# Tiled S5 products and a new order of rotation, rotary pass and output products in a hybrid decoder trunk

### What does this kernel compute?

```python
for layer in range(2):                      # x: 1 x 256 x 1024, float32
    xn = rms_norm(h, norm1_g[layer])
    qa, ka, va, qr, kr, vr, gr, us = split(xn @ w_in[layer])
    ya = mixer_dilated(qa, ka, va, ...)     # 4 heads of 64, rms norm + rotary, dilated windows, softmax
    yr = mixer_retention(qr, kr, vr, gr, ...)  # rotary, decay masks, group norm, silu gate
    yc = mixer_ssm(us, ...)                 # S5, 16 groups of 16 channels, 64 complex states
    h = h + concat([ya, yr, yc]) @ w_out[layer]
    xn2 = rms_norm(h, norm2_g[layer])
    h = h + (swiglu if layer == 0 else moe_swiglu_top2_of_8)(xn2)

def mixer_ssm(u, ...):
    x = einsum('bsgc,gpc->bsgp', u, bbar)               # complex
    h = associative_scan(h[s] = abar * h[s-1] + x[s])   # complex, over the sequence
    y = real(einsum('gcp,bsgp->bsgc', c, h)) + d_skip * u
    z = gelu(y)
    return z * sigmoid(z @ glu_w + glu_b)
```

### What was edited?

The kernel products (`Bb1`, `V`) write four 32-partition strips of one PSUM bank, no longer two banks in turn. The swap products are dropped: VectorE reads one half of the partitions and writes the other. The first and second rotation stand next to each other, ahead of the rotary pass on QR/KR, which now comes after the score reductions. The output products take `U` and `Hs` as the stationary operand and `Mt` and `V` as the moving one, in four strips of 32 partitions, and stand ahead of the turns of QR and KR. Their result has chunks on the partitions, so gelu's output is written to the scratch in runs of 16 channels, by four DMAs and not eight, read back as token rows (`zk`) and turned by TensorE into `zT`. The add of the skip weights moves from GpSimd to VectorE and the eight copies that build `Mt` from GpSimd's queue to SyncE's, ahead of the first output-weight tile.

```diff
+        zk = take("zk", 2, 256)
...
+        y_rows = lambda j: scr_y.rearrange("(t k) (q j c) -> j k q t c", k=NCH, j=4, c=GC)[j]
+        y_part = lambda j: G[NCH * j:NCH * (j + 1), :, :].rearrange("p a b -> p (a b)").rearrange(
+            "p (q t c) -> p q t c", q=4, c=GC)
...
+                    if k == 10:
+                        sp.wait_ge(K_ready, l + 1)
+                        for t in range(CH):
+                            sp.dma_start(Mt[GC * t:GC * (t + 1), :, CH - 1 - t:CH, :],
+                                         Kall[0:GC, :, 0:t + 1, :]).then_inc(toep_in, 16)
...
                 sp.wait_ge(gelu_ready, l + 1)
-                for t in range(1, CH, 2):
-                    dst = scr_y.rearrange("(g c) (s k) -> s c g k", c=GC, k=NCH)[t]
-                    sp.dma_start(dst, G[GC * t:GC * (t + 1), :, :]).then_inc(y_out_sp, 16)
+                for j in range(1, 4, 2):
+                    sp.dma_start(y_rows(j), y_part(j)).then_inc(y_out_sp, 16)
...
-                pool.wait_ge(K_raw, 4 * (l + 1))
-                g.tensor_tensor(Kall[0:GC, :, 0, :], Kall[0:GC, :, 0, :], R(l, "dskip", GROUPS, GC)[0:GC],
-                                ALU.add).then_inc(K_ready, 1)
-                pool.wait_ge(K_ready, l + 1)
-
-                for s in range(CH):
-                    pool.dma_start(Mt[GC * s:GC * (s + 1), :, CH - 1 - s:CH, :],
-                                   Kall[0:GC, :, 0:s + 1, :]).then_inc(toep_in, 16)
-
                 pool.wait_ge(gelu_ready, l + 1)
-                ysb = G
-                for t in range(0, CH, 2):
-                    dst = scr_y.rearrange("(g c) (s k) -> s c g k", c=GC, k=NCH)[t]
-                    pool.dma_start(dst, ysb[GC * t:GC * (t + 1), :, :]).then_inc(y_out, 16)
-                pool.wait_ge(y_out, 8 * CH * (l + 1))
-                pool.wait_ge(y_out_sp, 8 * CH * (l + 1))
-                pool.dma_start(zT.rearrange("p f s k -> p f (s k)"),
+                for j in range(0, 4, 2):
+                    pool.dma_start(y_rows(j), y_part(j)).then_inc(y_out, 16)
+                pool.wait_ge(y_out, 4 * CH * (l + 1))
+                pool.wait_ge(y_out_sp, 4 * CH * (l + 1))
+                pool.dma_start(zk,
                                scr_y.rearrange("(f p) n -> p f n", p=P)).then_inc(z_in, 16)
...
-                                 PB[6 + q % 2][0:GC, :], ACT.Copy).then_inc(K_raw, 1)
+                                 PB[7][32 * q:32 * q + GC, :], ACT.Copy).then_inc(K_raw, 1)
...
+                act.wait_ge(y_ps, l + 1)
+                s.activation(G.rearrange("p a b -> p (a b)"), PB[7], ACT.Gelu_apprx_tanh).then_inc(gelu_ready, 1)
+
                 for q in range(2):
                     act.wait_ge(qkT_ps, 4 * l + 2 + q + 1)
                     s.activation(qkT[:, 4 + 2 * q:6 + 2 * q, :].rearrange("p a b -> p (a b)"), PB[4 + q],
                                  ACT.Copy).then_inc(qkT_ready, 1)
 
-                act.wait_ge(y_ps, l + 1)
-                s.activation(G.rearrange("p a b -> p (a b)"), PB[7], ACT.Gelu_apprx_tanh).then_inc(gelu_ready, 1)
-
                 for hh in range(HEADS):
                     act.wait_ge(pT_ps, 4 * l + hh + 1)
                     s.activation(PT[:, hh, :], PB[2 + hh % 2][:, 0:384], ACT.Copy).then_inc(PT_ready, 1)
 
+                act.wait_ge(zT_ps, l + 1)
...
+                s.activation(zT.rearrange("p f a b -> p (f a b)"), PB[3], ACT.Copy).then_inc(zT_ready, 1)
...
+                def k_skip():
+                    dve.wait_ge(K_raw, 4 * (l + 1))
+                    v.tensor_tensor(Kall[0:GC, :, 0, :], Kall[0:GC, :, 0, :], R(l, "dskip", GROUPS, GC)[0:GC],
+                                    ALU.add).then_inc(K_ready, 1)
+
                 if l == 0:
                     low_l(BASE[l] + 8)
                     low_l(BASE[l] + 9)
+                    k_skip()
                 dve.wait_ge(rq_ready, l + 1)
                 rs = st[:, 32:48].rearrange("p (t h) -> p t h", t=NT)
                 for t in range(NT):
                 if l:
                     low_l(BASE[l] + 6)
                     low_l(BASE[l] + 7)
+                    k_skip()
 
                 flat = lambda w: w.rearrange("p a b -> p (a b)")
                 dve.wait_ge(x_ps, l + 1)
-                v.tensor_copy(flat(xsb), PB[6]).then_inc(x_sb, 1)
-                dve.wait_ge(x_sb, l + 1)
                 dve.wait_ge(rot_ready, l + 1)
-                lk.add(v.tensor_tensor(flat(t1), flat(xsb), flat(cosT), ALU.mult))
+                lk.add(v.tensor_tensor(flat(t1), PB[6], flat(cosT), ALU.mult))
+                for lo, to in ((0, 64), (64, 0)):
+                    lk.add(v.tensor_tensor(flat(t2)[to:to + 64], PB[6][lo:lo + 64], flat(sinT)[lo:lo + 64], ALU.mult))
                 if l:
                     low_l(BASE[l] + 8)
-                dve.wait_ge(perm_ps, 2 * l + 1)
-                lk.add(v.tensor_tensor(flat(t2), PB[7], flat(sinT), ALU.mult))
                 lk.wait()
-                lk.link(v.tensor_tensor(flat(t1), flat(t1), flat(t2), ALU.add))
+                lk.link(v.tensor_tensor(flat(t1), flat(t1), flat(t2), ALU.subtract))
                 if l:
-                    dve.wait_ge(y_out, 8 * CH * l)
-                    dve.wait_ge(y_out_sp, 8 * CH * l)
+                    dve.wait_ge(y_out, 4 * CH * l)
+                    dve.wait_ge(y_out_sp, 4 * CH * l)
                 v.tensor_tensor_scan(flat(G), flat(mg), flat(t1), 0.0, ALU.mult, ALU.add).then_inc(scan_ready, 1)
                 dve.wait_ge(scan_ready, l + 1)
+
+                lk.add(v.tensor_tensor(flat(t1), flat(G), flat(cosT), ALU.mult))
+                for lo, to in ((0, 64), (64, 0)):
+                    lk.add(v.tensor_tensor(flat(t2)[to:to + 64], flat(G)[lo:lo + 64], flat(sinT)[lo:lo + 64], ALU.mult))
                 if l:
                     low_l(BASE[l] + 9)
-
-                dve.wait_ge(proj_ready, PR + 8)
-                rope(QR, 32, C("cosR", NT, 32), C("sinR", NT, 32),
-                     [xs[:, 0, 256 * k:256 * k + 256] for k in range(4)], qr_ready, 4 * l)
-
-                lk.add(v.tensor_tensor(flat(t1), flat(G), flat(cosT), ALU.mult))
-                low_l(BASE[l] + 10)
-                dve.wait_ge(perm_ps, 2 * l + 2)
-                lk.add(v.tensor_tensor(flat(t2), PB[6], flat(sinT), ALU.mult))
                 lk.wait()
-                v.tensor_tensor(Hs[:, :, 1:NCH + 1], t1, t2, ALU.subtract).then_inc(hs_ready, 1)
+                v.tensor_tensor(Hs[:, :, 1:NCH + 1], t1, t2, ALU.add).then_inc(hs_ready, 1)
 
                 for hh in range(HEADS):
                     dve.wait_ge(s_ps, 4 * l + hh + 1)
                 lk.add(v.tensor_reduce(st[:, 84:88], E[:, :, 128:384], AX_X, ALU.max))
                 lk.wait()
                 v.tensor_scalar(st[:, 88:96], st[:, 80:88], -1.0, None, ALU.mult).then_inc(negm_ready, 1)
+
+                dve.wait_ge(proj_ready, PR + 8)
+                rope(QR, 32, C("cosR", NT, 32), C("sinR", NT, 32),
+                     [xs[:, 0, 256 * k:256 * k + 256] for k in range(4)], qr_ready, 4 * l)
+                low_l(BASE[l] + 10)
...
-                for q in range(4):
-                    if q < 2:
-                        pe.wait_ge(prepT_ev, 4 * l + 3 + q)
-                    else:
-                        pe.wait_ge(K_raw, 4 * l + q - 1)
-                    for k in range(4):
+
+                pe.wait_ge(prepT_ev, 4 * l + 4)
+                for k in range(4):
+                    for q in range(4):
                         gq = 4 * q + k
-                        last = m(PB[6 + q % 2][0:GC, 128 * k:128 * k + 128], Bb1[:, gq, :],
+                        last = m(PB[7][32 * q:32 * q + GC, 128 * k:128 * k + 128], Bb1[:, gq, :],
                                  V[:, gq, 0:CH, :].rearrange("p a b -> p (a b)"), start=True, stop=True)
-                    last.then_inc(prepT_ps, 1)
+                last.then_inc(prepT_ps, 4)
 
                 pe.wait_ge(u_in, 16 * CH * (l + 1))
-                pe.wait_ge(K_raw, 4 * l + 3)
                 for gq in range(GROUPS):
                     last = m(PB[6][:, NCH * gq:NCH * (gq + 1)], Wl[:, gq, :], U[:, gq, :],
                              start=True, stop=True)
                     pe.wait_ge(proj_ready, PR + 4)
                     block_of(l, 3, 4, [0])
 
-                pe.wait_ge(x_sb, l + 1)
-                pe.wait_ge(K_raw, 4 * l + 4)
-                m(PB[7], C("swap"), xsb.rearrange("p a b -> p (a b)"), start=True, stop=True).then_inc(perm_ps, 1)
-
                 def turn_qk(c0, bank):
                     for c in range(2):
                         for t in range(NT):
                 turn_qk(QC + 256, 3)
                 if l:
                     block_of(l, 3, 4)
-                pe.wait_ge(scan_ready, l + 1)
-                m(PB[6], C("swap"), G.rearrange("p a b -> p (a b)"), start=True, stop=True).then_inc(perm_ps, 1)
-
                 pe.wait_ge(proj_ready, PR + 12)
                 pe.wait_ge(qkT_ready, 4 * l + 2)
```

(46 more changed lines are left out.)

### What does the profiler show before the change?

One profiled execution on the slowest core, in us unless ns is written; L12 is line 12 of the kernel. 1 busy time (PEld: TensorE's weight loads), 2 busy tenths in 40 slices (PEclk: granted clock), 3 DMA queues, 4 the chain that ended last, 5 costly groups with the idle time before them and its releaser, 6 DMA issues.

```text
span 1476.6 us, 19664 instructions
## 1 busy us (share of the span) xinstructions
PE 1409.7 (95%) x7119; PEld 1192.2 (81%) x7119; DVE 1175.4 (80%) x1040; ACT 951.0 (64%) x839; POOL 157.9 (11%) x194
## 2 busy tenths in 40 slices
PE   7889899999998899999999999999999999999994
PEld 6777899998787688888878888888888887888883
DVE  5885578454575798988888898889898898889884
ACT  5433544344453677877787787787787777778772
POOL 4931437000300100000000000000000000000001
PEclk9979999999989999999999999999999999999997
DMA  7533577784642899999999999999999999999992
GB/s 280 179 73 98 181 235 253 248 261 145 173 123 79 303 390 387 338 388 396 385 341 394 396 336 396 396 333 395 394 351 383 395 388 349 394 390 342 395 380 102
DMA packets 201216, 449.07 MB, mean 304 GB/s; under 512 B 10224, under 2 KB 33232, under 8 KB 201008
## 3 DMA queue, kind: packets, MB, share of 16 engines
q1 hardware_dynamic: 198320, 441.24, 82.2%
q0 software_dynamic: 2848, 7.21, 2.0%
HBM read 427.85 MB, written 19.40 MB: 303 GB/s over the span
## 4 chain that ended last, share of the span: by engine, by line
PE 81%; DVE 7%; DMA 4%; POOL 3%; ACT 3%; issue 1%; SPq 0%; ACTq 0%; POOLq 0%; DVEq 0%
PE psum L1507 25%; PE psum L1509 25%; PE psum L1508 25%; DVE llo L1009 2%; PE psum L1821 2%; DVE wlo L1333 1%; DMA ringA<-in_ffn_w_down 1%; DMA ringA<-in_ffn_w_gate 1%; ACT whi L935 1%; PE psum L1618 1%; PE psum L1617 1%; DMA par<-in_params 1%; ACT lhi L788 1%; ACT L935 1%; DMA ya<-scratch_rows,row 0%
## 5 line engine op out<-in xcount | busy, mean ns | idle before, releaser
L1333 DVE TENSOR_TENSOR wlo<-ringM,whi 128x2048 fp32r<-128x2048 f32 x240 | 547.7, 2292 | 87.5 <-ACT whi L935 87.5
L935 ACT ACTIVATE whi<-ringM 128x2048 fp32r<-128x2048 f32 x240 | 458.3, 1915 | 91.2 <-PE psum L1509 91.1
L1507 PE MATMUL psum<-whi,xgh 128*128 128x512 f32 x896 | 354.4, 396 | 6.6 <-DVE wlo L1333 6.6
L1509 PE MATMUL psum<-whi,xgl 128*128 128x512 f32 x896 | 349.4, 390 | 0.0
L1508 PE MATMUL psum<-wlo,xgh 128*128 128x512 f32 x896 | 348.7, 389 | 0.0
L1333 DVE TENSOR_TENSOR wlo<-ringA,whi 128x2048 fp32r<-128x2048 f32 x96 | 219.4, 2291 | 16.6 <-ACT whi L935 16.0
L1009 DVE TENSOR_TENSOR llo<-ringA,lhi 128x1024 fp32r<-128x1024 f32 x122 | 147.0, 1247 | 103.8 <-ACT lhi L788 103.4
L788 ACT ACTIVATE lhi<-ringA 128x1024 fp32r<-128x1024 f32 x122 | 122.6, 1055 | 160.2 <-PE psum L1509 121.3
L1507 PEld LDWEIGHTS psum<-whi,xgh 128*128 128x128 f32 x896 | 168.3, 188 | 42.7 <-DVE wlo L1333 9.6
L1509 PEld LDWEIGHTS psum<-whi,xgl 128*128 128x128 f32 x896 | 168.2, 188 | 35.9
L935 ACT ACTIVATE whi<-ringA 128x2048 fp32r<-128x2048 f32 x96 | 184.1, 1917 | 19.9 <-PE psum L1509 19.9
(11 more groups left out here) (278 smaller groups left out, 1741.8 us busy)
## 6 DMA issues: line engine op xcount, KB each, us to landing
ringM<-in_moe_w_up SPq DMA_DIRECT2D x96, 1024.0 KB, 8.9
ringM<-in_moe_w_down SPq DMA_DIRECT2D x80, 1024.0 KB, 7.8
ringM<-in_moe_w_gate SPq DMA_DIRECT2D x64, 1024.0 KB, 8.8
ringA<-in_moe_w_gate SPq DMA_DIRECT2D x48, 1024.0 KB, 7.7
ringA<-in_moe_w_down SPq DMA_DIRECT2D x32, 1024.0 KB, 8.5
ringA<-in_w_in SPq DMA_DIRECT2D x20, 1024.0 KB, 5.1
ringA<-in_moe_w_up SPq DMA_DIRECT2D x16, 1024.0 KB, 6.4
ringA<-in_ffn_w_gate SPq DMA_DIRECT2D x11, 1024.0 KB, 6.6
```

Source lines behind the costliest of these rows:

```text
L935: s.activation(whi[:, mt % RS, :], ringM[mt % RM], ACT.Copy).then_inc(whi_ready, 1)
L1333: v.tensor_tensor(wlo[:, mt % RS, :], ringM[mt % RM], whi[:, mt % RS, :].bitcast(F32), ALU.subtract).then_inc(wlo_ready, 1)
L1507: m(o, ah, bh, start=start, stop=False, skip_group_check=True)
L1509: return m(o, al, bh, start=False, stop=stop, skip_group_check=True)
```

### What were the times without the change?

| what | value |
|---|---|
| median of 3 runs | 1474.42 us (1473.09 to 1481.16) |
| profiled execution | 1478.42 us, span 1476.6 us |
| TensorE busy | 1409.7 us (95%) |
| VectorE busy | 1175.4 us (80%) |
| ScalarE busy | 951.0 us (64%) |
| GpSimd busy | 157.9 us (11%) |
| chain that ended last | PE 81%, DVE 7%, DMA 4%, POOL 3%, ACT 3% |
| split `llo<-ringA,lhi`, L1009, x122 | 147.0 us, 1247 ns each (two per weight tile, 2.35 us) |

### Did it help?

The kernel needs nearly the same time, 0.42% more.

The changed kernel takes 1480.7 us (median of 20 runs, 1473.89 to 1488.99) where the kernel before takes 1474.66 us (median of 20, 1471.63 to 1481.16). The ratio is 1.0042, with a 95% interval of 1.0029 to 1.0054: slower by 0.4%, or 6 us. The range given was 1462 to 1474, and the forecast was a small gain. The profiled executions are 1478.42 us before and 1483.39 us after, so both lie a little above their medians.

What follows compares the result with a forecast made beforehand. TensorE and VectorE taking turns in the two mixers were taken to set the time, with later stages only shifting. Gains of 4.5 + 2 = 6.5 us gave 1468 us, range 1462 to 1474.

Steps and rivals of the forecast that it cites:

- The scores would start 3 to 4 us earlier: Both mixers, TensorE: without swap products and the eviction between kernel-product halves, scores begin 3 to 4 us earlier in layer 0, about as much in layer 1.
- The output products would take under 8 us instead of 13.6: S5 output products on TensorE: 32 products at most 0.24 us each instead of 0.43, less if the four column strips overlap.
- The decay products would end 4 and 1.5 us earlier, the retention outputs would start 5.5 and 3 us earlier: Layers 0 and 1: VectorE's decay products end about 4 and 1.5 us earlier; TensorE's retention outputs gain 5.5 and 3 us.
- The turn of z would cost 1 us per layer, partly exposed: TensorE, both mixers: the new turn of z costs 1 us in each layer, only partly exposed.
- The strongest way to the other side: 16-float runs and early DMA-queue waits on kernel copies delay z and output weights 6 us per layer: 1480 us; slower overall: 0.06.
- The rotary pass: VectorE, both mixers: the second pass, 4.5 us, now follows the scores and, with two 2.35 us splits, precedes the decay products.

### Why was the prediction wrong?

The main cause of the measured outcome: S5's result z now comes back from its DRAM scratch after TensorE has reached the transpose of it (the turn of z), and the attention outputs stand behind that turn. TensorE idles (1.2 us in layer 0, 2.3 us in layer 1), and in layer 1 it does the work behind the wait at half clock. z is late because SyncE issues half of its stores behind the loads of the last two output-weight tiles, 2 MB, which themselves wait for VectorE. The faster products make gelu start 9.8 us earlier in layer 0 (99.94 against 109.72), but SyncE's two stores left 5.3 us after gelu began and took 6.3 to 7 us to land instead of 2.

Three changes show it, each made alone. With only SyncE's two stores moved ahead of the two tiles in both layers, the kernel took 1473.4 us instead of 1480.7; with all four stores on GpSimd's queue, 1471.9 us; with the stores left as they were and the turn of z moved behind the attention outputs, 1475.1 us. In none of the three do TensorE's products wait for z. SyncE's wait for VectorE is not all of it: with the rotary pass put back ahead of the scores the stores left 0.8 us after gelu began, right behind both loads, took 7.7 us to land, TensorE waited 3.6 to 3.8 us for z, and the kernel took 1482.6 us.

Point by point:

- **The scores would start 3 to 4 us earlier in each layer: nearly right.** They started 2.9 us earlier in layer 0, or 4.2 us measured from the first S5 product of that mixer, which in this execution came 1.3 us late. In layer 1 they started 5.4 us earlier, of which 2.9 us were carried in from ahead of its mixer, so 2.5 us are its own. In layer 0 SyncE's wait for the S5 kernel and its eight copies, issued from 70.9 to 76.5, put off the load of the first output-weight tile (issued at 76.55 instead of 65.37); ScalarE waited 13.0 us for that tile ahead of the evictions of the last projection block, and TensorE idled 6.3 us before the scores. No run took this apart.
- **The output products would take under 8 us instead of 13.6: right in direction, far too high.** They took 2.4 us in layer 0. The estimate had one product in 0.24 us; four products, one in each column strip, pass together in 0.22 us at full clock and 0.43 us at half clock. The prediction named this overlap and put no number on it.
- **The decay products would end 4 and 1.5 us earlier, the retention outputs would start 5.5 and 3 us earlier: right in layer 0, missed in layer 1.** In layer 0 it was 3.1 and 4.6 us (4.4 and 5.9 us from the first S5 product on). In layer 1 it was 2.0 and 3.5 us, but with the 2.9 us carried in taken off, the decay products ended 0.8 us later and the retention outputs started 0.7 us earlier. The sum counted 3 us for that layer as its own. The decay products came 19.8 us after the scores instead of 16.4: the rotary pass behind the scores costs VectorE more there than was put down for it (with the pass put back ahead of the scores they came 15.3 us after).
- **The turn of z would cost 1 us per layer, partly exposed: this step failed.** The turn itself took 0.7 to 0.8 us. Its place in TensorE's order, behind the return of z and ahead of the attention outputs, was the expensive part. From the start of the retention outputs to the output-weight products the time grew from 11.6 to 15.0 us in layer 0 and from 11.6 to 18.6 us in layer 1. The layer 1 number holds a wait of 2.3 us for z and 4.4 us for running the work behind it at half clock (13.4 us instead of 9.0 with the stores first). The output-weight products lost 1.6 us more.
- **The way of z back to TensorE (gelu, stores, read-back) had no term in the sum.** Only the rival below named it. From gelu to the read-back it took 5.0 us before and 13.5 us after in layer 0. About 3 us of the difference are SyncE's place behind the loads (with all stores on GpSimd it took 10.7 us). Most of the rest is slower landing: there GpSimd waited 5.9 us behind its last store, against 1.8 us in the kernel before. With the turn of z moved behind the attention outputs and nothing else, the kernel took 1475.1 us, ratio to before 1.0007 (0.9991 to 1.0022): the same late z costs little when TensorE has other work.
- **The strongest way to the other side named z held up and 1480 us, close to the measured time.** It named the right result, z, but not the reasons, so its number is partly luck. One reason was the short runs of 16 floats. SyncE's stores with the same short runs landed in 3.1 us (layer 0) and 3.4 us (layer 1) when they stood ahead of the weight tiles, against 1.9 and 2.0 us before for stores of half the size, so the runs explain 1.4 us of a store at most, not 5. The other was the queue's early wait on the kernel copies: it delayed a weight tile in layer 0, as said above, and it is still there in the kernels that took 1471.9 and 1473.4 us.
- **The rotary pass was taken as the term that limits the gain.** Put back ahead of the scores, it brought the decay products 4.5 us forward in layer 1 and the kernel still took 1482.6 us, because z came last. Only with the stores out of the way did VectorE's order set the end: with SyncE's stores first, the chain that ended last runs through the rotary pass, the two splits (4.6 us) and the decay products in both layers, and layer 1 takes 31.6 us from scores to output weights where the kernel before takes 29.6. That was the state that the prediction assumed, and there the gain over the kernel before was 1 us, inside the noise, with the stores first (1473.4) and 2.8 us with all of them on GpSimd (1471.9), not 6.5. What part of the missing gain is VectorE's order alone was not measured.

Both kernels run a stretch of these mixers at half clock: the kernel before under its slow S5 products (0.50 from 95 to 110 us), the changed kernel with the stores first under the turns and retention products (0.50 from 100 to 110 us). The prediction took no account of it, and what it costs was not taken apart.

### What carries over to other kernels?

When an engine's work gets faster, look at what its result meets in the DMA queues at the new time: here small stores came to stand behind a load that waits for another engine, and among 2 MB of weights. Issue such a store ahead of the load or from another engine, and put independent products between the arrival and the instruction that waits for it. A short wait of TensorE can cost more than its length, by the clock of the work behind it: here 2.3 us of waiting came with 4.4 us of slower work. And when gains of several stages are added up, measure each from the start of its own stage: here 2.9 us of what looked like a gain in layer 1 had been carried in.

### What was not expected of the hardware?

- In layer 1 a wait of 2.3 us before the turn of z, at the end of 10 us in which TensorE was busy for 4.9 us, was followed by half clock. In layer 0 a wait of 1.2 us, at the end of 10 us with 7.7 us busy, was not. The same work took 13.4 and 9.1 us.
- Two 64 KB stores from SyncE landed in 3.1 to 3.4 us ahead of two 1 MB loads, and in 7.7 to 7.8 us behind them, though nothing held up their issue. GpSimd's stores, with the same loads under way, landed in a median of 4.2 to 7.0 us, so another queue did not shield them; where they left 1.7 us ahead of the loads (layer 1 of the changed kernel), it was 3.0 us.
- 32 products with a stationary operand of 32 columns took 2.4 us in four column strips. The Trainium skill, "TensorE: Matmul & The Clock Gate", section "Part 3: Packing small matmuls — row/col tiling", gives a measured speedup of 2.38 for three column strips; no run here has the strips without the other changes. The products went from 13.6 us at half clock to 2.4 us, a factor of 5.7, of which the clock is a part. At full clock in layer 1, one product started every 0.22 us before (428.00, 428.22, 428.44) and four every 0.22 us after (421.81, 422.03, 422.25), a factor of 4; what the strips and what the exchanged operands give of it was not taken apart.
